# Two 2 MB weight transfers merged into one of 4 MB, in an expert loop of a streaming encoder layer

## The chip, the cores and the metric

One NeuronCore of a Trainium2 chip runs the whole program. The metric is the device time in microseconds. TensorE is called PE here, VectorE DVE, ScalarE ACT, GpSimd POOL and SyncE SP. PEld is TensorE's weight load, PEq and SPq are the sequencers of PE and SP. Experts are counted from 0 in the code: "expert 2" is the third of 32.

## The reference

One layer of a chunk-causal encoder, for 256 prompt tokens and 32 sample tokens with a cache. First comes a LayerNorm, one projection, a sparse attention and a pooling; they end some 180 us into the span and the change doesn't touch them. Then comes a mixture of 32 experts, in float32, and this is where the time goes:

```python
def _moe(h, w_router, b_router, w1, b1, w2, b2):
    ...
    out = jnp.zeros_like(xt)
    for e in range(N_EXPERTS):          # 32
        gu = xt @ w1[e] + b1[e]         # w1[e]: 1024 x 2048 float32, 8 MB
        gate = jnp.minimum(gu[:, :D_FF], SWIGLU_LIMIT)
        up = jnp.clip(gu[:, D_FF:], -SWIGLU_LIMIT, SWIGLU_LIMIT)
        act = (up + 1) * (gate * jax.nn.sigmoid(SWIGLU_ALPHA * gate))
        out = out + gates[:, e:e + 1] * (act @ w2[e] + b2[e])   # w2[e]: 1024 x 1024, 4 MB
```

Each token uses 4 of the 32 experts. All weights of all experts are read once, 12 MB per expert.

## The kernel before

The tokens that chose an expert are gathered into a block of 64 rows by one-hot matmuls, the expert's two products are made for that block, and the result is scattered back with the gates. Experts with more than 64 tokens run more blocks from the same weights. PE works through expert e in this order: the w1 products (`up_products`, L830), the combination of the last expert's results (L875, L804, L839), the first half of the w2 products (`down_products`, L855), a few small products, the second half of w2 (L855), and what prepares the next expert (L865, L868, L821).

Weights pass through a ring in SBUF, `ring[P, NSLOT, SLOT]`: 6 slots of 2 MB (128 partitions x 16 KB). Slots 0 to 3 hold w1 of one expert, slots 4 and 5 its w2. Both weights are laid out so that one partition takes 4 neighbouring rows of the matrix:

```python
w1_v = w1[0].rearrange("e (h p c) n -> e h p (c n)", h=2, c=4)
w1_t = ring[:, 0:4, :].rearrange("p s (k n) -> p (s k) n", k=2)
```

Half h of w1 is thus 128 runs of 32 KB in HBM. `w1_part(e, s)` takes the first or the second 16 KB of every run, so slots 0 and 1 are one half, slots 2 and 3 the other.

SP issues all of these transfers, in the order of the slots, with `load(e, s)` (L445 to L449): wait until `slot_free[s]` says that PE is done with the slot's last contents, then issue. The transfer adds 16 to `w_in_slot[s]` when it has landed. Experts 1 and 2 are written out, experts 3 to 30 are an SP loop (L454), and expert 31 is written out again, with its last slot in four transfers of 512 KB. Since all issues stand in one queue, a wait for a slot holds back the slots behind it.

On PE, `up_products` (L816 to L834) goes through 8 pieces k of w1, two per slot, 8 matmul instructions of PE per piece in the trace (16 per slot). Ahead of each even k it waits for `w_in_slot[k // 2]`, and after each odd k it adds 1 to `slot_free[k // 2]`. Experts 0 and 1 are written out on PE, experts 2 to 30 are a loop with a register as e (L962), expert 31 is written out. After expert 31's products the result is summed on PE (L970, L977, L985), normalised on DVE and ACT, and stored.

Of the kernel before, what the change touches and what calls it, by code (L numbers as in the profile page):

```python
# [38 lines left out]
def encoder_kernel(nc, ins, outs):  # L39
# [25 lines left out]
    NSLOT = 6  # L65
# [3 lines left out]
    with ExitStack() as ctx:  # L69
        def sb(name, shape, dt=F32):  # L70
            return ctx.enter_context(nc.sbuf_tensor(name, shape, dt))

        def sem(name):
            return ctx.enter_context(nc.semaphore(name))


        ring = sb("ring", [P, NSLOT, SLOT])
# [152 lines left out]
        w_in_slot = [sem(f"w_slot{s}") for s in range(NSLOT)]  # L230
# [48 lines left out]
        slot_free = [sem(f"slot_free{s}") for s in range(NSLOT)]  # L279
# [53 lines left out]
        def col(e):  # L333

            return slice(e, e + 1) if isinstance(e, int) else bass.ds(e, 1)


        w1_v = w1[0].rearrange("e (h p c) n -> e h p (c n)", h=2, c=4)
# [17 lines left out]
        def w1_part(e, s):  # L356

            return w1_v[e, s // 2, :, s % 2 * SLOT:(s % 2 + 1) * SLOT]
# [5 lines left out]
        def spot(k):  # L364

            return k % 4 * 2 + k // 4
# [12 lines left out]
        def _(sp):  # L379
# [65 lines left out]
            def load(e, s):  # L445

                src = w1_part(col(e), s) if s < 4 else w2_v[col(e), s - 4]
                sp.wait_ge(slot_free[s], e)
                sp.dma_start(ring[:, s, :], src.rearrange("e p n -> p (e n)")).then_inc(w_in_slot[s], 16)  # L449

            for e in range(1, 3):
                for s in range(NSLOT):
                    load(e, s)
            with sp.Fori(3, NE - 1) as e:  # L454
                for s in range(NSLOT):
                    load(e, s)
            for s in range(NSLOT - 1):
                load(NE - 1, s)
            sp.wait_ge(slot_free[5], NE - 1)
# [60 lines left out]
        def _(pe):  # L520
# [3 lines left out]
            def rows_to_tokT(ready):  # L524

                for t, (t0, n, _) in enumerate(tiles):
                    if t >= 1:
                        keep_warm(3)
                    pe.wait_ge(normed, t + 1)
                    for j in range(KT):  # L530
                        last = tr(ps[:, t * 2 + j // 4 if t < 2 else 4, (j % 4) * P:(j % 4) * P + n] if t < 2 else
                                  ps[:, 4, j * TS:(j + 1) * TS],
                                  rows[0:n, t, j:D:KT], ident[0:n, 0:n])
                        if t < 2 and j % 4 == 3:
                            last.then_inc(ready, 1)
                    if t == 2:
                        last.then_inc(ready, 1)
# [40 lines left out]
            for t, (t0, n, _) in enumerate(tiles):  # L578
                bank, at = (1, t * (P + KW)) if t < 2 else (2, 0)
                tr(ps[0:n, bank, at:at + P], kvT[:, t0:t0 + n], ident[:, :])  # L580
                last = tr(ps[0:n, bank, at + P:at + P + KW], kwT[0:KW, t0:t0 + n], ident[0:KW, 0:KW])
                if t >= 1:
                    last.then_inc(kvrow_ps, 1)
# [146 lines left out]
            def rows_to_ps(t, banks):  # L730

                _, n, _ = tiles[t]
                pe.wait_ge(ln_done, NT + t + 1)
                for j in range(KT):
                    dst = ps[:, banks[j // 4], (j % 4) * P:(j % 4) * P + n] if t < 2 \
                        else ps[:, banks[0], j * n:(j + 1) * n]
                    last = tr(dst, rows[0:n, t, j:D:KT], ident[0:n, 0:n])
                    if t < 2 and j % 4 == 3:
                        last.then_inc(h1T_ps, 1)
                if t == 2:  # L740
                    last.then_inc(h1T_ps, 1)
# [74 lines left out]
            def up_products(x, e, free):  # L816

                for c in range(2):
                    for g in range(2):
                        a = c * F + g * 512  # L820
                        mm(ps_gu[g * BLK:(g + 1) * BLK, c, :], sel[:, :], bias_parts[:, a:a + 512],  # L821
                           start=True, stop=False)
                for k in range(KT):
                    if k % 2 == 0:
                        pe.wait_ge(w_in_slot[k // 2], 16 * (e + 1))
                    w = w1_t[:, k]
                    for c in range(2):
                        for g in range(2):
                            a = c * F + g * 512
                            last = mm(ps_gu[g * BLK:(g + 1) * BLK, c, :], x[:, spot(k), :], w[:, a:a + 512],  # L830
                                      start=False, stop=(k == KT - 1))
                    if free and k % 2 == 1 and k < KT - 1:
                        last.then_inc(slot_free[k // 2], 1)
                return last  # L834
# [53 lines left out]
            def expert(e, last=False):  # L888
                more = pe.value_load(blocks_i[0:1, 0, col(e)], min_val=0, max_val=LAST_BLK - 1)
                with pe.If(more > 0):  # L890
                    base = pe.value_load(blocks_i[0:1, 1, col(e)], min_val=0, max_val=NE * LAST_BLK)
                    with pe.Fori(0, more) as i:
                        b = base + i
                        pe.wait_ge(xT_ready, e + 1)

                        pe.wait_ge(y_ready, e + 1)
                        gather_rows(x_pick, x_pick_ready, b + 1, x_x_rows, e)
                        turn_pick(x_pick, x_ps_g, col(e), x_giveT_done)
                        turn_x(x_gx_ready, b + 1, x_x_gathered)
                        pe.wait_ge(x_xT_ready, b + 1)  # L900
                        pe.wait_ge(sel_ready, e + 1)
                        up_products(x_xT, e, False).then_inc(x_gu_done, 1)
                        pe.wait_ge(x_giveT_ready, b + 1)
                        pe.wait_ge(x_h_ready, b + 1)
                        turn_h().then_inc(x_hT_done, 1)
                        pe.wait_ge(x_hT_ready, b + 1)
                        down_products(e, 0, False)
                        down_products(e, 1, False).then_inc(x_y_done, 1)
                        pe.wait_ge(x_y_ready, b + 1)
                        for t in range(NT):  # L910
                            x_combine(t, x_comb_done[t])
                            pe.wait_ge(x_acc_done[t], b + 1)
                pe.wait_ge(xT_ready, e + 1)
                pe.wait_ge(sel_ready, e + 1)
                if last:
                    start_sum(0)
                    start_sum(2)
                up_products(xT, e, True).then_inc(slot_free[3], 1)
                if last:
                    pe.wait_ge(y_ready, NE)  # L920
# [717 lines left out]
```

## Time and profile before

| what | value |
|---|---|
| time, median of 3 runs | 1137.19 us (1137.1 to 1140.32) |
| the profiled execution's own time | 1133.97 us |
| its span, first to last instruction | 1132.2 us |
| mean granted TensorE clock | 0.985 |
| PE busy | 1061.5 us, 94% of the span |
| DVE, ACT, POOL busy | 394.8, 194.4, 14.8 us |
| bytes moved | 421.91 MB, 373 GB/s over the span |

The span is that of one execution, and the device time around it is 1.8 us longer. PE's busy time counts an instruction until its modelled end, so 94% doesn't say that PE sets the end. The page splits the span in 40 slices of 28.3 us, about one expert each; the expert stage begins near slice 7. Its chain of work that ended last follows each step back to what released it, and it gives 45% to transfers into the ring and 44% to PE.

### The profile page before, as it was taken

What the parts mean: (1) busy time and instruction counts of PE and PEld (TensorE: products, weight loads), DVE (VectorE), ACT (ScalarE), POOL (GpSimd) and SP (SyncE); (2) the same over time, 40 slices, a digit from 0 to 9 for tenths busy, and PEclk for the clock granted to TensorE, in tenths of its full rate; (3) what the DMA queues carried; (4) which work ended last, traced back from release to release, by engine and by line L of the source; (5) the groups of instructions that cost most, each with busy time, mean ns of one, the idle gap of its engine ahead of it and who ended that gap; (6) DMA issues with size and microseconds to landing.
All of it is one profiled execution on the core that took longest, in us unless ns stands there. A gap on an engine that the chain in (4) does not pass through costs nothing.

```text
span 1132.2 us, 13880 instructions
## 1 busy us (share of the span) xinstructions
PE 1061.5 (94%) x5375; PEld 443.4 (39%) x5376; DVE 394.8 (35%) x679; ACT 194.4 (17%) x436; POOL 14.8 (1%) x25
## 2 busy tenths in 40 slices
PE   8989999989999999999999999999999999999995
PEld 7767565333333333333333333333333333333331
DVE  7683356322222222222222222222222222222224
ACT  3233210111111111111111111111111111111113
POOL 1003000000000000000000000000000000000000
PEclk9989997989999999999999999999999999999998
DMA  9750243989999999999999999999999999999992
GB/s 323 266 223 1 77 186 121 393 380 415 429 430 429 427 428 431 428 427 428 431 428 427 429 431 427 427 429 431 427 428 431 428 427 428 431 428 428 428 423 100
DMA packets 37633, 421.91 MB, mean 373 GB/s; under 512 B 6333, under 2 KB 6973, under 8 KB 13066
## 3 DMA queue, kind: packets, MB, share of 16 engines
q1 hardware_dynamic: 37418, 420.93, 88.7%
q10 hardware_dynamic: 192, 0.66, 0.2%
q8 instruction: 16, 0.26, 0.1%
q14 instruction: 7, 0.06, 0.0%
HBM read 420.11 MB, written 1.46 MB: 372 GB/s over the span
## 4 chain that ended last, share of the span: by engine, by line
DMA 45%; PE 44%; DVE 8%; issue 1%; ACT 1%; DVEq 0%; SPq 0%; ACTq 0%
DMA ring<-in_w_dram 45%; PE ps L830 20%; PE ps L855 7%; PE ps L563 4%; PE ps L677 3%; PE ps L875 1%; DVE area L1549 1%; PE ps L660 1%; PE ps L542 1%; DVE area L1540 1%; DVE area L1543 1%; DVE area L1536 1%; PE ps L777 1%; PE ps L813 1%; DVE area L1537 1%
## 5 line engine op out<-in xcount | busy, mean ns | idle before, releaser
L830 PE MATMUL ps<-ring,area 128*64 128x512 f32 x2048 | 454.9, 598 | 24.4 <-DMA ring<-in_w_dram 23.9
L830 PEld LDWEIGHTS ps<-ring,area 128*64 128x64 f32 x2048 | 143.0, 138 | 318.9 <-issue 259.5
L855 PE MATMUL ps<-ring,area 128*64 128x512 f32 x1024 | 231.9, 595 | 0.0
L1536 DVE TENSOR_SCALAR area<-ps 128x512 f32<-128x512 f32 x32 | 22.1, 691 | 381.5 <-PE ps L830 381.5
L1549 DVE TENSOR_TENSOR area<-area,ps 128x1024 f32<-128x1024 f32 (+1 forms) x93 | 112.9, 1214 | 52.2 <-PE ps L875 52.2
L855 PEld LDWEIGHTS ps<-ring,area 128*64 128x64 f32 x1024 | 69.8, 136 | 124.7 <-issue 122.3
L1170 ACT ACTIVATE area<-area 128x512 f32<-128x512 f32 x32 | 20.1, 630 | 493.4 <-DVE area L1536 493.4
L1528 DVE SCALAR_TENSOR_TENSOR y_sb<-ps,gcol,y_sb 64x512 fp32r<-64x512 f32 x62 | 46.5, 750 | 98.4 <-ACT y_sb L1142 98.0
L875 PE MATMUL ps<-y_sb,giveT 128*128 128x512 f32 x186 | 67.5, 444 | 11.9 <-DVE area L1549 11.9
L804 PE MATMUL ps<-area 128*64 128x512 bf16 x558 | 66.1, 382 | 1.1 <-DVE area L1463 1.1
L1142 ACT ACTIVATE y_sb<-ps,gcol 64x512 fp32r<-64x512 f32 x62 | 42.4, 683 | 92.4 <-PE ps L855 91.7
L563 PE MATMUL ps<-tokT,area 128*128 128x288 f32 (+1 forms) x224 | 58.2, 422 | 0.0
L563 PEld LDWEIGHTS ps<-tokT,area 128*128 128x128 f32 (+1 forms) x224 | 43.1, 194 | 14.0 <-issue 0.9
L1189 ACT COPY area<-ps 128x512 f32<-128x512 f32 x31 | 18.2, 587 | 154.4 <-PE ps L813 154.4
L875 PEld LDWEIGHTS ps<-y_sb,giveT 128*128 128x128 f32 x186 | 28.1, 191 | 42.1 <-issue 24.3
L804 PEld LDWEIGHTS ps<-area 128*64 128x64 bf16 x558 | 28.9, 109 | 34.7 <-issue 11.0
L677 PE MATMUL ps<-area,tokT 128*128 128x512 f32 (+1 forms) x96 | 35.2, 595 | 0.6 <-DVE tokT L1401 0.6
L1469 DVE CAST sel<-same_exp 96x64 bf16 (+1 forms) x32 | 6.1, 191 | 82.0 <-PE ps L855 82.0
L839 PE MATMUL ps<-ident,area 128*128 128x128 f32 x128 | 23.8, 308 | 6.4 <-DVE area L1543 6.4
L813 PEld LDWEIGHTS ps<-ident,tokT 128*128 128x128 f32 x124 | 17.3, 209 | 25.2 <-issue 25.2
L1463 DVE TENSOR_TENSOR area<-iota_slot,place 128x384 bf16<-128x384 f32 (+2 forms) x33 | 18.0, 546 | 23.7 <-issue 23.6
L839 PEld LDWEIGHTS ps<-ident,area 128*128 128x128 f32 x128 | 17.9, 208 | 21.4 <-DVE area L1543 21.3
(227 smaller groups left out, 619.9 us busy)
## 6 DMA issues: line engine op xcount, KB each, us to landing
ring<-in_w_dram SPq DMA_DIRECT2D x191, 2048.0 KB, 22.0
area<-in_w_o_dram SPq DMA_DIRECT2D x1, 4096.0 KB, 13.2
area<-in_w_in_dram SPq DMA_DIRECT2D x1, 2560.0 KB, 16.4
area<-in_w_in_dram SPq DMA_DIRECT2D x1, 2336.0 KB, 9.4
area<-in_w_in_dram SPq DMA_DIRECT2D x1, 2048.0 KB, 20.5
ring<-in_w_dram SPq DMA_DIRECT2D x4, 512.0 KB, 19.9
lnb<-in_ln_g_dram SPq DMA_DIRECT2D x3, 512.0 KB, 10.5
lnb<-in_ln_b_dram SPq DMA_DIRECT2D x3, 512.0 KB, 11.4
```

The source lines that it names most:

```text
L563: last = mm(ps[0:w, proj_bank(i), 0:TOK], w_in_sb[chunk][:, j, c0:c0 + w], tokT[:, j, :], start=(j == 0), stop=(j == KT - 1))
L677: last = mm(dst, tokT[:, k, t0:t0 + n], w_o_sb[:, k, half * 512:(half + 1) * 512], start=(start and k == ks[0]), stop=(stop and k == ks[-1]))
L804: last = mm(ps[g * BLK:(g + 1) * BLK, 2, :], one[:, t, 0, :], rows_b[:, t, part, g * 512:(g + 1) * 512], start=(t == 0 and part == 0), sto ...
L813: last = tr(ps[:, 2, c * P:(c + 1) * P], gx[:, c:512:4], ident[:, :])
L830: last = mm(ps_gu[g * BLK:(g + 1) * BLK, c, :], x[:, spot(k), :], w[:, a:a + 512], start=False, stop=(k == KT - 1))
L839: last = tr(dst[:, c * P:(c + 1) * P], h_sb[:, c:512:4], ident[:, :])
L855: last = mm(ps_y[g * BLK:(g + 1) * BLK, :], hT[:, c, h, :], w2_t[:, h, c, g * 512:(g + 1) * 512], start=False, stop=(h == 1 and c == 3))
L875: last = mm(dst[:, g, :], giveT[:, t * P:(t + 1) * P], y_sb[:, g * 512:(g + 1) * 512], start=True, stop=True)
L1142: nc.scalar.activation(y_sb[0:BLK, g * 512:(g + 1) * 512], ps_y[r, :], ACT.Copy, scale=gcol[r, :]).then_inc(done, 1)
L1528: ins = v.scalar_tensor_tensor(y_sb[BLK:P, g * 512:(g + 1) * 512], ps_y[r, :], gcol[r, :], y_sb[0:BLK, g * 512:(g + 1) * 512].bitcast(F32) ...
L1536: v.tensor_scalar(g_sb, ps_gu[:, 0, :], LIMIT, None, ALU.min).then_inc(gate, 1)
L1549: v.tensor_tensor(acc, acc, src[0:n, :, :], ALU.add).then_inc(done, 1)
```

## The change

A new `load_pair(e, s)` waits for slots s and s + 1, and fetches a whole 4 MB half of w1 in one transfer: 128 runs of 32 KB, into the two neighbouring slots, with one semaphore, that of slot s. It is used for both halves of w1 of experts 2 to 30. w2, and all weights of experts 0, 1 and 31, are loaded as before.

On PE the waits follow. Ahead of k = 0 and k = 4 the wait is the same, and it now stands for the whole half. Ahead of k = 2 and k = 6 there is a wait only in the experts that are written out, 0, 1 and 31. The semaphores of slots 1 and 3 count three loads in all, those of experts 0, 1 and 31.

```diff
-            for e in range(1, 3):
-                for s in range(NSLOT):
-                    load(e, s)
+            def load_pair(e, s):
+
+                sp.wait_ge(slot_free[s], e)
+                sp.wait_ge(slot_free[s + 1], e)
+                sp.dma_start(ring[:, s:s + 2, :], w1_v[col(e), s // 2, :, :].rearrange("e p n -> p (e n)"))\
+                    .then_inc(w_in_slot[s], 16)
+
+            for s in range(NSLOT):
+                load(1, s)
+            load_pair(2, 0)
+            load_pair(2, 2)
+            load(2, 4)
+            load(2, 5)
             with sp.Fori(3, NE - 1) as e:
-                for s in range(NSLOT):
-                    load(e, s)
+                load_pair(e, 0)
+                load_pair(e, 2)
+                load(e, 4)
+                load(e, 5)
             for s in range(NSLOT - 1):
                 load(NE - 1, s)
...
                 for k in range(KT):
-                    if k % 2 == 0:
+                    if k % 4 == 0:
                         pe.wait_ge(w_in_slot[k // 2], 16 * (e + 1))
+                    elif k % 4 == 2 and isinstance(e, int):
+
+                        pe.wait_ge(w_in_slot[k // 2], 16 * min(e + 1, 3))
```

SP's loop over experts 3 to 30, before (an ISA row is the wait ahead of the transfer under it; 128x4096 is 2 MB):

```order
L449 ISA [waits slot_free0]
L449 DMA ring<-in_w_dram 128x4096
L449 ISA [waits slot_free1]
L449 DMA ring<-in_w_dram 128x4096
L449 ISA [waits slot_free2]
L449 DMA ring<-in_w_dram 128x4096
L449 ISA [waits slot_free3]
L449 DMA ring<-in_w_dram 128x4096
```

and now:

```order
L455 ISA [waits slot_free1,slot_free0]
L455 DMA ring<-in_w_dram 128x8192
L455 ISA [waits slot_free3,slot_free2]
L455 DMA ring<-in_w_dram 128x8192
L449 ISA [waits slot_free4]
L449 DMA ring<-in_w_dram 128x4096
```

The four issues for w1 became two, and each stands behind the release of its second slot.

PE's loop over experts 2 to 30, the w1 products, before (w_slot0 is the semaphore `w_in_slot[0]`; an order row is a matmul of the program, which the trace shows as two instructions):

```order
L830 MATMUL ps<-ring,area 64x512 [waits w_slot0]
L830 MATMUL ps<-ring,area 64x512 x7
L830 MATMUL ps<-ring,area 64x512 [waits w_slot1]
L830 MATMUL ps<-ring,area 64x512 x7
L830 MATMUL ps<-ring,area 64x512 [waits w_slot2]
L830 MATMUL ps<-ring,area 64x512 x7
L830 MATMUL ps<-ring,area 64x512 [waits w_slot3]
L830 MATMUL ps<-ring,area 64x512 x7
```

and now (L830 has become L845):

```order
L845 MATMUL ps<-ring,area 64x512 [waits w_slot0]
L845 MATMUL ps<-ring,area 64x512 x15
L845 MATMUL ps<-ring,area 64x512 [waits w_slot2]
L845 MATMUL ps<-ring,area 64x512 x15
```

The products and their order are the same. Of four waits two are left, each for a whole half of w1.

## Rows read from the trace of the kernel before

**Rows 1.** The page: DMA share and GB/s in 40 slices, and two groups
```profile
DMA  9750243989999999999999999999999999999992
GB/s 323 266 223 1 77 186 121 393 380 415 429 430 429 427 428 431 428 427 428 431 428 427 429 431 427 427 429 431 427 428 431 428 427 428 431 428 428 428 423 100
...
ring<-in_w_dram SPq DMA_DIRECT2D x191, 2048.0 KB, 22.0
```

**Rows 2.** Waits, whole span: engine line, releaser: us in total, times, longest
```profile
PE ps L830 <- DMA ring<-in_w_dram: 23.9, 20, 1.2
```

**Rows 3.** Chain of work that ended last: start us, us, what
```profile
278.34 13.76 PE ps L830 x64
...
473.67 13.76 PE ps L830 x64
...
512.24 3.68 PE ps L830 x16
...
1044.68 25.47 DMA ring<-in_w_dram
...
1070.20 3.68 PE ps L830 x16
...
1087.47 3.65 PE ps L970 x8
1091.67 13.73 PE ps L830 x64
1110.82 6.90 PE ps L855 x32
```

**Rows 4.** PE's timeline, 541 to 572 us: start us, us, instructions [idle before]
```profile
541.63 3.65 PE L830 MATMUL ps<-ring,area 128*64 128x512 f32 x16 [1.25 <-DMA ring<-in_w_dram]
...
559.29 10.47 PE L830 MATMUL ps<-ring,area 128*64 128x512 f32 x48
571.00 1.51 PE L830 MATMUL ps<-ring,area 128*64 128x512 f32 x6 [1.24 <-DMA ring<-in_w_dram]
```

**Rows 5.** Windows of 1 us from 252 us: busy times, PEclk, DMA share, GB/s
```profile
252.00:253.00 1.00, 1.00 (x6) 0.41 (x4) 0.00 (x0) 0.00 (x0) 0.00 (x0) 0.70 0.23 98
253.00:254.00 1.00, 1.00 (x8) 0.31 (x4) 0.00 (x0) 0.00 (x0) 0.00 (x0) 1.00 0.00 0
254.00:255.00 1.00, 1.00 (x7) 0.32 (x5) 0.00 (x0) 0.00 (x0) 0.00 (x0) 1.00 0.00 0
255.00:256.00 1.00, 1.00 (x8) 0.45 (x6) 0.00 (x0) 0.00 (x0) 0.00 (x0) 1.00 1.14 262
```

**Rows 6.** SP's timeline near 219 and 254 us, and L449's durations in ns
```profile
219.53 3.76 SPq L449 DMA_DIRECT2D ring<-in_w_dram  x2
...
254.06 3.76 SPq L449 DMA_DIRECT2D ring<-in_w_dram  x2
...
L449 SPq DMA_DIRECT2D ring<-in_w_dram x185: 328/333/356, 188.7 to 1082.5; - x185
```

**Rows 7.** DMA between 500 and 1000 us: packets, and issues with KB each
```profile
DMA packets 14719, 214.23 MB, mean 428 GB/s; under 512 B 1644, under 2 KB 1644, under 8 KB 1644
...
ring<-in_w_dram SPq DMA_DIRECT2D x103, 2048.0 KB, 22.6
```

**Rows 8.** Windows with runs of 2336 B, 4 KB, 16 KB: last column GB/s
```profile
6.00:10.00 4.00, 3.28 (x23) 2.90 (x22) 3.42 (x11) 2.76 (x4) 0.00 (x0) 1.00 1.04 394
66.00:74.00 8.00, 4.92 (x30) 4.20 (x31) 7.12 (x28) 2.70 (x4) 0.00 (x0) 0.86 1.02 413
541.63:1070.20 528.57, 495.86 (x2521) 177.80 (x2521) 152.66 (x198) 77.98 (x162) 0.00 (x0) 1.00 1.01 429
```

## The prediction

> **What bounds the kernel now.** I read the page first, then the waits, the chain that ended last, and then windows of the stretches in which the change acts. The page shows TensorE busy and the DMA rate flat at 427 to 431 GB/s from about 280 us to nearly the end, with one kind of transfer behind it: 2 MB pieces of weights into the ring [rows 1]. The waits say which of the two gives way: PE's matmuls of w1 stood still 20 times for a transfer, 23.9 us in all, 1.2 us at most [rows 2]. The chain shows when. From the fourth to the eleventh expert it is PE alone, 7 experts from 278.34 to 473.67 us, 27.90 us each. From 512.24 to 1070.20 us it is a ladder of "25.5 us transfer, 3.68 us of L830": 19 experts in 557.96 us, 29.37 us each, six transfers of 4.894 us [rows 3]. So the DMA queue bounds the middle. PE's timeline of one such expert shows the place: PE waits only before its last 16 w1 products (slot 3), 1.2 us, and the 48 before it go through in 10.47 us [rows 4]. From the landing of expert 30's slot 3 (1070.15 us) to the end the chain holds no transfer of weights: it is PE's again [rows 3].
>
> Why does the ladder not start earlier? The ring once ran full. While PE is at expert 2's first slot the queue has nothing to do: 0 GB/s from 253 to 255 us, data again from 255 us [rows 5], after the issue at 254.06 us that waits for slot 0 of expert 2; the next follows 3.42 us later, at about 257.5 us (the view shows two issues in 3.76 us, and one lasts 0.33; 3.76 - 0.33 = 3.43, and L830 needs 13.76 / 4 = 3.44 per slot; I take 3.42) [rows 3, 6]. From there to expert 30 the queue never rests. The end is therefore: restart of the queue, plus the time of the bytes, plus what PE does after the last landing that it waited for.
>
> **The change, term by term.** 58 pairs of 2 MB transfers become 58 of 4 MB, in experts 2 to 30. The loads of experts 0, 1 and 31 stay.
>
> *Restart of the queue: +3.42 us.* The pair of expert 3 needs slots 0 and 1 of expert 2 free, so it is issued where slot 1's load is issued now, 3.42 us after slot 0's [rows 6]. The queue is empty there, so all of it is lost. Expert 2's own first pair is also issued later (slots 0 and 1 of expert 1 are freed at 219.53 and 3.42 us later [rows 6]), but whatever that costs is swallowed by the idle stretch of 253 to 255 us [rows 5] and costs nothing; without that idle stretch it would cost up to 3.4 us.
>
> *Can the queue run dry again?* The tightest place is the next one: expert 4's pair waits for expert 3's slot 1, at 278.34 + 6.88 = 285.2 us (half of 13.76 [rows 3]), plus about 1.2 us from issue to data (254.06 to 255 and a bit [rows 5, 6]), 286.4 us. The queue's work for expert 3 would last from 258.7 us for 29.2 us, to 287.9 us. It is fed 1.5 us before it is empty, and each further expert adds 29.2 - 27.9 = 1.3 us. I take nothing. In the ladder the second pair is issued as soon as PE is done with the last one, and then the queue still holds about 12 us of work.
>
> *Packets: -4.0 us.* Each of the 16 DMA engines takes 8 rows of a transfer. Between 500 and 1000 us there are 14719 packets, 1644 of them tiny, for 103 transfers [rows 7]: 16 tiny ones and 127 of 16 KB per transfer. With runs of 2336 bytes the queue reached 394 GB/s, with runs of 4 KB 413, with 16 KB 429 [rows 8]. Per engine these are 94.9 ns, 158.7 ns and 611.1 ns per run. The two longer ones give 7.9 ns per run that doesn't grow with its bytes, the shortest and the longest give 9.0. I take 8.4. A merged pair has 8 runs and one tiny packet fewer per engine: 67 ns for the runs, up to 8 for the tiny one, 72 ns taken. Times 56 pairs (expert 2's two lie ahead of the idle stretch): 4.0 us. No row shows a run of 32 KB. The bounds are: nothing at all if the run travels as two packets; and all that isn't bytes in the two transfers, 2 x (4.894 - 4.826) = 0.136 us (4.826 being 8 x 16384 bytes at the 27.16 bytes/ns between the 4 KB and the 16 KB rows), 7.6 us for 56. I stay close to the middle, since the three run lengths lie on one line.
>
> A rule of the Trainium skill prices this lower: "DMA: Bandwidth & Descriptors", section on why small descriptors are slow, has about three cycles fixed per packet, and with the 850 MHz that it gives for the fabric that would be 3.5 ns and 1.8 us in all, so a sum of +5.1. The 394 GB/s of the short runs [rows 8] speak against it.
>
> *The last wait: +3.44 us.* Now slots 2 and 3 of expert 30 land one after the other, and PE has done slot 2's 16 products when slot 3 arrives; 3.68 us of products follow the landing [rows 3]. With one semaphore for both, PE starts the 32 products at the landing of the pair: a quarter of 13.76 us more [rows 3]. In the middle of the ladder this costs nothing. After a pair's landing PE has 7.1 us of products and about 14.1 us of other work (27.9 - 13.8), is then 21.2 us on, and the next first pair landed at about 19.5; its 6.9 us bring PE to 28.1, and it waits a little over 1 us for the second pair at 29.2. The wait is the one of today, one slot earlier. Only at the end, where no further landing covers it, PE stays 3.44 us behind: the products of L970, the products of expert 31 and the tail follow on PE [rows 3], and expert 31's single slots are there in time (slot 3 at 1070.2 + 29.4 - 0.6 = 1099, needed at 1091.67 + 2.9 + 10.3 = 1104.9).
>
> *SP and PE sequencers: 0.* Two issues of 0.33 us and two waits fewer per expert, on queues that wait anyway.
>
> Sum: +3.42 - 4.0 + 3.44 = **+2.9 us**. The profiled execution took 1133.97 us (span 1132.2), 3.2 us below the median of 1137.19; I put the sum on the median: **1140.1 us**, 0.25% more. About 0.3% (3.4 us) is what a measurement of this kernel can tell from no change.
>
> **The rivals.** *A. The run is cut in two (0.17).* If 32 KB go out as two 16 KB packets, only the tiny packet is saved, at most 56 x 8 ns = 0.4 us. The sum is then +6.5, **1143.7 us**. For it: no packet here is longer than 16 KB. Against: nothing shows a limit. *B. Long transfers gain more than their packets, the other side (0.12).* If the byte rate itself rises with the run, the two delays are paid back when a pair saves more than (3.42 + 3.44) / 56 = 0.12 us, and the kernel is measurably faster from 0.18 us on; at 0.24 us per pair (2.5% of a pair's 9.79 us) it is 6.6 us faster, **1130.6 us**. Against: the whole time that isn't bytes is 0.136 us per pair by [rows 3, 8], and three run lengths lie on one line. In the far case the ladder vanishes and PE's 23.9 us of waits [rows 2] are the ceiling of the gain. The Trainium skill's page "DMA: Bandwidth & Descriptors" has a rule this way: its fit gives each transfer about 2 us beside its bytes, which for 58 transfers would be far past that ceiling. The ladder's 4.894 us per 2 MB leaves no such 2 us in a queue that is kept full [rows 3]. *C. The fixed time per run is about half of what I read (0.08)*, because the windows of short runs hold starts of transfers too: 2.0 us saved, **1142.0 us**. *D. The queue runs dry once or twice where I have 1.5 us to spare (0.07)*: each time up to a microsecond, **1141.5 us** and above.
>
> **How the numbers follow.** My forecast has 0.56, with 1138 to 1142 of its own, and since its middle lies 0.5 us inside the bound, a fourth of that counts as slower: 0.41 same, 0.14 slower, 0.01 faster. A gives 0.16 slower and 0.01 same, C 0.07 and 0.01, D 0.05 and 0.02, B 0.11 faster and 0.01 same. Rounded, faster 0.12, same 0.46, slower 0.42. The range runs from 1135.0, which leaves out most of B, to 1144.5, which holds A and most of the scatter of the runs.
>
> **What would show it.** In the changed profile: per pair 16 x 9 = 144 packets fewer, 8352 for all 58; the ladder at 29.2 us per expert; the idle stretch near 253 us longer by 3.4 us; 32 products of L845 after the last landing instead of 16; the ladder starting at about expert 7 instead of 11. I am wrong if the ladder's step is 29.35 us (A) or below 29.0 (B), if the queue has holes after 260 us (D), or if the stretch from the last landing to the end isn't 3.4 us longer.

## The result

The median of the changed kernel is 1140.12 us (20 runs, 1136.26 to 1143.51), that of the kernel before 1137.14 us (20 runs, 1133.75 to 1140.42). The ratio is 1.0024 with a 95% interval of 1.0013 to 1.0036: 2.7 us slower, between 1.5 and 4.1. The interval leaves out zero, though 2.7 us stays under the 3.4 us that the prediction took as the least a measurement can tell from no change. The forecast was 1140.1 us. The profiled execution took 1138.47 us with a span of 1136.7 us, 4.5 us more than the one of before.

The page of the changed kernel, the lines on the DMA and its issues:

```profile
DMA  9750243898999999999999999999999999999991
GB/s 322 264 223 1 77 171 120 357 415 369 431 430 432 430 430 440 427 427 438 427 429 437 426 431 435 426 432 434 426 432 434 426 434 432 426 434 432 424 420 49
DMA packets 29281, 421.90 MB, mean 371 GB/s; under 512 B 5405, under 2 KB 6045, under 8 KB 12138
...
ring<-in_w_dram SPq DMA_DIRECT2D x58, 4096.0 KB, 20.3
ring<-in_w_dram SPq DMA_DIRECT2D x75, 2048.0 KB, 18.2
```

There are 58 transfers of 4 MB, and 29281 packets; the page of before has 37633. The difference, 8352, is 58 x 144: a run of 32 KB is one packet. Slices of 426 and 434 GB/s stand where 427 to 431 stood [rows 1]. Most likely that is only how the longer packets are booked, whole in one slice or the next: the row of 260 us below has a DMA share of 1.69 in a single microsecond.

The chain of work that ended last (start us, us, what), which answers to [rows 3]:

```profile
280.01 13.76 PE ps L845 x64
...
399.16 7.11 PE ps L845 x32
...
1049.31 21.86 DMA ring<-in_w_dram
1071.22 7.11 PE ps L845 x32
...
1091.93 3.65 PE ps L985 x8
1096.13 13.73 PE ps L845 x64
...
1115.29 6.90 PE ps L870 x32
```

The step of the ladder is (1071.22 - 399.16) / 23 = 29.22 us, 29.37 before [rows 3]. 32 products follow each landing instead of 16. The first landing that PE waits for is that of expert 7, not expert 11.

PE's timeline of one such expert, against [rows 4]:

```profile
545.29 7.09 PE L845 MATMUL ps<-ring,area 128*64 128x512 f32 x32 [1.10 <-DMA ring<-in_w_dram]
...
566.38 7.03 PE L845 MATMUL ps<-ring,area 128*64 128x512 f32 x32
574.51 7.09 PE L845 MATMUL ps<-ring,area 128*64 128x512 f32 x32 [1.09 <-DMA ring<-in_w_dram]
```

It is one wait of 1.1 us, as before, one slot earlier.

The queue's idle stretch in expert 2, windows of 1 us with GB/s in the last column, against [rows 5], and SP's issue that ends it, against [rows 6]:

```profile
256.00:257.00 1.00, 1.00 (x6) 0.30 (x4) 0.00 (x0) 0.00 (x0) 0.00 (x0) 1.00 0.58 246
257.00:258.00 1.00, 1.00 (x8) 0.35 (x6) 0.00 (x0) 0.00 (x0) 0.00 (x0) 1.00 0.08 33
258.00:259.00 1.00, 1.00 (x8) 0.41 (x6) 0.00 (x0) 0.00 (x0) 0.00 (x0) 1.00 0.04 16
259.00:260.00 1.00, 1.00 (x6) 0.30 (x4) 0.00 (x0) 0.00 (x0) 0.00 (x0) 1.00 0.00 0
260.00:261.00 1.00, 1.00 (x8) 0.35 (x6) 0.00 (x0) 0.00 (x0) 0.00 (x0) 1.00 1.69 492
```

```profile
259.22 0.36 SPq L455 DMA_DIRECT2D ring<-in_w_dram  x1
```

The prediction expected this idle stretch to be 3.4 us longer, and it isn't. What the DMA share lacks to 1 adds up to 3.3 us here (256 to 260 us), and to 3.3 us before (251 to 255 us); in the second profiles of both kernels (7 and 8 below) it is 5.4 and 4.7 us. Expert 2's own pairs are late as well, so the queue also ran empty later. The delay has to be read from the issue.

The issue came at 259.22 us, 5.16 us later than the 254.06 of before [rows 6]. Not all of it is the change's: expert 2's products ran 248.20 to 264.20 us before and 251.06 to 265.86 after (rows of both chains below). Measured back from their end, the issue stood 10.14 us ahead before and 6.64 us ahead now. The change's part is 3.5 us.

```profile
248.20 16.00 PE ps L830 x64
```

```profile
251.06 14.80 PE ps L845 x64
```

Two readings free the comparison of what happens ahead of the loop. The **stretch** runs from the start of expert 3's w1 products to the start of the products behind expert 30's last landing, the **tail** from there to the end of the span. Before: 791.86 and 62.0 us. After: 1071.22 - 280.01 = 791.21, and 65.5 us. The sum is 2.8 us more, where 2.9 was forecast: -0.65 for restart and packets together, +3.5 for the last wait. The rest of the 4.5 us between the two spans (1.67 us) was there when expert 3 began.

### The profile page after: what moved, and what is told of

It reads as the page before. It is cut to its first block, busy times and chain, and to the rows that moved or that the text cites. A ratio compares the mean times of both kernels' runs of the same rounds, so it can differ in the third digit from the quotient of the medians.

```text
span 1136.7 us, 13768 instructions
## 1 busy us (share of the span) xinstructions
PE 1063.0 (94%) x5375; PEld 445.6 (39%) x5376; DVE 394.6 (35%) x679; ACT 194.4 (17%) x436; POOL 14.8 (1%) x25
## 2 busy tenths in 40 slices
DMA packets 29281, 421.90 MB, mean 371 GB/s; under 512 B 5405, under 2 KB 6045, under 8 KB 12138
## 4 chain that ended last, share of the span: by engine, by line
DMA 46%; PE 44%; DVE 7%; issue 1%; ACT 1%; SPq 0%; DVEq 0%; ACTq 0%
DMA ring<-in_w_dram 46%; PE ps L845 24%; PE ps L870 5%; PE ps L575 4%; PE ps L689 3%; PE ps L672 1%; PE ps L554 1%; PE ps L890 1%; DVE area L1564 1%; PE ps L789 1%; PE ps L639 1%; PE ps L985 0%; DVE area L1555 0%; DVE area L1558 0%; PE ps L825 0%
## 5 line engine op out<-in xcount | busy, mean ns | idle before, releaser
L845 PE MATMUL ps<-ring,area 128*64 128x512 f32 x2048 | 453.3, 596 | 26.2 <-DMA ring<-in_w_dram 25.9
L845 PEld LDWEIGHTS ps<-ring,area 128*64 128x64 f32 x2048 | 144.0, 138 | 318.1 <-issue 265.4
## 6 DMA issues: line engine op xcount, KB each, us to landing
area<-in_w_o_dram SPq DMA_DIRECT2D x1, 4096.0 KB, 13.3
```

## The experiments

All are compared with runs of the kernel before on the same chip. A ratio is the time over that of the kernel before, with its 95% interval. Numbers 7 and 8 are unchanged kernels, for a second profile. The readings of all of them stand in the table at the section's end.

**1. Only PE's waits coarser.** The kernel before, with

```diff
-                    if k % 2 == 0:
+                    if k % 4 == 0:
                         pe.wait_ge(w_in_slot[k // 2], 16 * (e + 1))
+                        pe.wait_ge(w_in_slot[k // 2 + 1], 16 * (e + 1))
```

> The kernel before (single 2 MB transfers), with only PE's waits coarsened: ahead of slots 0 and 2 it waits for both slots of the half. Three readings of the profile are used in all these runs: the step of the ladder (29.37 us before, 29.22 after); the stretch from the start of expert 3's w1 products to the last landing that PE waits for, in expert 30 (791.8 us before, 791.2 after), which earlier stages don't touch; and from there to the end (62.0 before, 65.5 after). My theory (three terms: restart +3.4, packets -4.1, last wait +3.4): step 29.37, stretch 791.8, tail 65.4, time +3.4 us over before. Rival 1 (the waits move more than the end, because PE stalls in every expert): step above 29.4. Rival 2 (a coarser wait costs nothing, the tail of the changed kernel grew for another reason): tail 62.0, time as before.

Measured: ratio 1.0018 (1.0002 to 1.0034), step 29.37, tail 65.4. The ladder keeps its step and the tail alone grows by one slot's products, so both rivals fall. The stretch is 794.1, not 791.8. In this execution PE stood still for only 0.42 us at the entry of its loop, where the profile of before has 3.73; expert 2's products took 13.75 us at full clock and expert 3 began 5 us earlier. The queue had no idle stretch, so its bytes set the time from there on, and an earlier start of expert 3 only lengthens the stretch. Whether the edit has a part in the short standstill isn't known: the only other short one (1.43 us) is in run 3, whose PE program also has two waits in a row, and the other ten profiles have 3.7 to 5.0 us. The last landing is 2.85 us earlier than before. The chain and the windows of GB/s of this run:

```profile
245.37 13.75 PE ps L831 x64
273.27 13.76 PE ps L831 x64
...
1045.26 21.95 DMA ring<-in_w_dram
1067.35 7.10 PE ps L831 x32
```

```profile
252.00:254.00 2.00, 2.00 (x12) 0.84 (x10) 0.00 (x0) 0.00 (x0) 0.00 (x0) 1.00 1.07 459
254.00:256.00 2.00, 2.00 (x12) 0.76 (x10) 0.00 (x0) 0.00 (x0) 0.00 (x0) 1.00 0.94 401
```

**2. Only SP's waits coarser.** The kernel before, where experts 2 to 30 issue two single transfers behind both waits:

```diff
+            def load_two(e, s):
+                sp.wait_ge(slot_free[s], e)
+                sp.wait_ge(slot_free[s + 1], e)
+                for r in (s, s + 1):
+                    sp.dma_start(ring[:, r, :], w1_part(col(e), r).rearrange("e p n -> p (e n)")).then_inc(w_in_slot[r], 16)
```

> The kernel before with only SP's waits coarsened in experts 2 to 30: the 2 MB transfers of slots 0 and 1 are both issued when slot 1 is free, those of slots 2 and 3 when slot 3 is; PE's waits as before. My theory: the idle stretch of the queue in expert 2 grows by one slot's products, so step 29.37, stretch 791.8 + 3.4 = 795.2, tail 62.0, time +3.4 us over before. Rival 1 (the late issue is hidden, the stretch of the changed kernel is explained by a smaller gain of the packets): stretch 791.8, time as before. Rival 2 (the queue also runs dry in later experts): stretch 797 or more.

Measured: ratio 1.0034 (1.0019 to 1.0049), stretch 1075.66 - 280.21 = 795.4, tail 62.0, step 29.36. These are the forecast's numbers, and both rivals fall: the restart costs 3.6 us, once (3.2 against the stretch of the second profile of before).

```profile
280.21 13.76 PE ps L843 x64
...
1021.46 24.80 DMA ring<-in_w_dram
1050.82 24.79 DMA ring<-in_w_dram
1075.66 3.68 PE ps L843 x16
```

**3. More packets, as many transfers.** The changed kernel, where each half goes in two transfers of 2 MB, each with 8 KB of both slots. PE waits for both semaphores ahead of each half (its lines are left out here):

```diff
+                for q in range(2):
+                    r = slice(q * SLOT // 2, (q + 1) * SLOT // 2)
+                    sp.dma_start(ring[:, s:s + 2, r],
+                                 w1_v[col(e), s // 2, :, :].rearrange("e p (h n) -> p (e h) n", h=2)[:, :, r])\
+                        .then_inc(w_in_slot[s + q], 16)
```

> The changed kernel with the same waits for both slots on SP and PE, but each 4 MB half goes as two 2 MB transfers of 8 KB runs in place of one with 32 KB runs. As many transfers as before, twice the packets of before. My theory (8.4 ns per packet and engine, nothing per transfer but its tiny packet): 16 packets more per half than before at 8.4 ns are 0.134 us, so the step is 29.37 + 0.27 = 29.63, the stretch 791.8 + 3.4 + 28 x 0.27 = 802.8, the tail 65.4, the time +14.4 us over before. Rival (what the merge saves is a cost of the transfer, not of the packet): step 29.37, stretch 795.2, tail 65.4, time +6.9 us over before.

Measured: ratio 1.0117 (1.0093 to 1.0140), 13.3 us over before where 14.4 were expected, median 1149.11 us, step (1081.35 - 339.69) / 25 = 29.67, stretch 804.5, tail 65.4. A cost of the transfer would have left the step at 29.37, so that rival falls. 32 packets more per engine and expert cost 29.67 - 29.37 = 0.30 us, 9.4 ns each, where 8.4 was taken. That excess, 28 x 0.03 us, is half of the 1.7 us by which the stretch is longer than expected. The other half was not looked into; as in run 1 the standstill at the loop's entry was short (1.43 us) and the queue had no idle stretch, which lengthened the stretch there too.

```profile
276.82 13.76 PE ps L846 x64
...
339.69 7.10 PE ps L846 x32
...
1030.17 21.37 DMA ring<-in_w_dram
1059.85 21.36 DMA ring<-in_w_dram
1081.35 7.10 PE ps L846 x32
```

**4. The last expert with pairs taken out.** The changed kernel, with expert 30 written out behind PE's loop:

```diff
+        PAIR_A, PAIR_B = 2, 29
+        paired = [False]
...
-            with sp.Fori(3, NE - 1) as e:
+            with sp.Fori(3, PAIR_B + 1) as e:
...
+            for e in range(PAIR_B + 1, NE - 1):
+                for s in range(NSLOT):
+                    load(e, s)
...
-                    elif k % 4 == 2 and isinstance(e, int):
+                    elif k % 4 == 2 and not paired[0]:
 
-                        pe.wait_ge(w_in_slot[k // 2], 16 * min(e + 1, 3))
+                        n = e + 1 - (PAIR_B + 1 - PAIR_A) if isinstance(e, int) and e > PAIR_B else e + 1
+                        pe.wait_ge(w_in_slot[k // 2], 16 * n)
...
-            with pe.Fori(2, NE - 1) as e:
+            paired[0] = True
+            with pe.Fori(PAIR_A, PAIR_B + 1) as e:
+                expert(e)
+            paired[0] = False
+            for e in range(PAIR_B + 1, NE - 1):
                 expert(e)
```

> The changed kernel with pairs in experts 2 to 29 only; expert 30 is loaded in 2 MB pieces and written out on PE behind the loop, with a wait per slot. My theory: the last wait's term goes, so tail 62.0; 27 experts with pairs behind the restart in place of 28: stretch 791.8 + 3.4 - 27 x 0.146 = 791.3; time 0.5 us under before (about 3 us under the changed kernel). Rival 1 (the tail grew for another reason than the wait): tail 65.4, time +2.9 over before. Rival 2 (code written out behind the loop makes PE wait for its instructions, up to 4 us as at the loop's entry): tail 63 to 66 with an idle stretch of PE that no transfer ends.

Measured: ratio 1.0013 (1.0000 to 1.0025). My number was missed: the time from the start of expert 3 to the end is 855.25 us, 1.4 us under the changed kernel and not 3.4. Nor did PE stand still at the expert written out (rival 2). The chain shows that PE waits for nothing in expert 30:

```profile
1018.50 21.86 DMA ring<-in_w_dram
1040.41 7.11 PE ps L852 x32
...
1061.66 13.76 PE ps L852 x64
```

After expert 29's landing PE owes 3.44 us, as after every pair. Expert 30's slot 3 would be there at 1040.4 + 29.4 = 1069.8, and its 3.68 us end at 1073.5; PE got to that point at 1075.4. An expert that the queue sets gives back only 29.37 - 27.90 = 1.5 us, the wait that PE would have had. I had treated the debt as gone with one single expert.

**5. Three single experts.** As 4, with experts 28 to 30 single and written out:

```diff
-        PAIR_A, PAIR_B = 2, 29
+        PAIR_A, PAIR_B = 2, 27
```

> As the changed kernel, with pairs in experts 2 to 27, and experts 28, 29 and 30 loaded in 2 MB pieces and written out on PE. With expert 30 alone single, PE was still 2 us late: after a pair's landing it owes 3.44 us, and it gains back only 29.37 - 27.90 = 1.47 us per expert that the queue sets. My theory: three single experts give back all of it, so a single landing is waited for again in expert 29 or 30, and the tail is 62.0; stretch from expert 3's w1 products to the last slot of expert 30: 791.8 + 3.4 - 25 x 0.146 = 791.6; time 0.2 us under before, some 3 us under the changed kernel. Rival (what remained with expert 30 alone is a cost of the written-out code): still 1.5 us or more over that, with no transfer waited for in expert 30.

**6. Pairs in experts 10 to 27 only.** As 5, and PE and SP have a loop of their own for experts up to 9:

```diff
-        PAIR_A, PAIR_B = 2, 27
+        PAIR_A, PAIR_B = 10, 27
...
+            with pe.Fori(2, PAIR_A) as e:
+                expert(e)
```

> Pairs in experts 10 to 27 only: two loops on PE and on SP (experts 2 to 9 single, 10 to 27 pairs), experts 28 to 30 written out. My theory: no restart term, because by expert 10 the queue has more than 6 us of work left when a pair is issued, and no last wait; what is left is the packets: 18 x 0.146 = 2.6 us under before, faster than both kernels. The ladder's step is 29.22 in the pairs. Rival 1: the second loop's entry stops PE for about 4 us, as the first does, and the queue then runs dry near expert 10: 0 to 3 us over that. Rival 2: the queue isn't the bound where I think it is, and the time is that of before.

Measured: 5 has a ratio of 1.0044 (1.0027 to 1.0060), 6 of 1.0039 (1.0022 to 1.0057), 5.0 and 4.4 us slower than before, where 0.2 and 2.6 us less were expected. The chains show a wait of PE for nothing that they name ("issue"), at the code of an expert written out, after which the first products are slow. In 5 it is expert 30, the third one behind the loop:

```profile
1062.48 3.53 issue
1066.01 1.06 PE ps L839 x4
1067.07 14.75 PE ps L852 x64
```

and in 6 experts 28 and 29:

```profile
1005.30 1.82 issue
1032.96 3.56 issue
```

In 6, in addition, the 32 products behind the second loop's first landing took 8.81 us instead of 7.11, with a granted clock of 0.83 over 10 us, so for about a third of them at 1.2 GHz, the lower of the two levels, and not at 2.4:

```profile
485.48 8.81 PE ps L852 x32
```

```profile
480.00:490.00 10.00, 7.72 (x30) 2.31 (x28) 0.00 (x0) 0.00 (x0) 0.00 (x0) 0.83 0.94 401
```

So these two couldn't judge the theory: they add PE code, and PE's standstills at it cost more than the merge saves. (Run 4 adds such code too, for one expert, and had none in its profile.) They left open whether mixing pairs and single pieces has a price of its own.

**7 and 8. The two kernels once more, for a second profile each.**

> The changed kernel once more, for a second profile. In its profile PE stood still for 3.96 us at the entry of its loop (expert 2) for no reason that the profile shows, and ran at half clock behind it; in two of the experiments that stall was 1.4 us or absent. If the stall belongs to the execution, it differs here, and the idle stretch of the queue differs with it; if it belongs to the code, it is 3.96 us again. The ladder's step (29.22) and the tail (65.5) are the same in both cases.

> The kernel before once more, for a second profile. The stall at the loop's entry was 3.73 us there, the idle stretch of the queue about 3.8 us in all. If the stall belongs to the execution, it differs here. Step 29.37 and tail 62.0 in both cases.

The stall ahead of expert 2 was 4.94 us in the changed kernel (3.96 in its first profile) and 4.75 in the kernel before (3.73 in its first). So it varies by about 1 us from one execution to the next, and is there in both kernels. The step and the tail don't move with it, and the stretch hardly does: steps 29.22 and 29.37, tails 65.4 and 62.0, stretches 791.36 and 792.23. The changed kernel is 2.5 us longer from expert 3 on in this pair of profiles, 2.8 in the first.

**9. Pairs in experts 7 to 27, PE's program untouched.** The kernel before with another SP program; PE keeps a wait per slot, and SP raises the second slot's semaphore itself:

```diff
+            def load_pair(e, s):
+
+                sp.wait_ge(slot_free[s], e)
+                sp.wait_ge(slot_free[s + 1], e)
+                sp.dma_start(ring[:, s:s + 2, :], w1_v[col(e), s // 2, :, :].rearrange("e p n -> p (e n)"))\
+                    .then_inc(w_in_slot[s], 16)
+                sp.sem_inc(w_in_slot[s + 1], 16)
...
+            with sp.Fori(3, 7) as e:
+                for s in range(NSLOT):
+                    load(e, s)
+            with sp.Fori(7, 28) as e:
+                load_pair(e, 0)
+                load_pair(e, 2)
+                load(e, 4)
+                load(e, 5)
+            for e in range(28, NE - 1):
+                for s in range(NSLOT):
+                    load(e, s)
```

> In the last two experiments PE stood still for 3.5 us at the code of an expert written out behind the loop, and in the one with two loops it ran at half clock behind the second entry too. Here PE's program is that of the kernel before, word for word: experts 2 to 30 in one loop, a wait per slot. Only SP differs: pairs in experts 7 to 27, where SP itself adds 16 to the second slot's semaphore. My theory: no restart term (by expert 7 the queue has some 6 us of work left at a slot's release, 3.4 of them are used up), no last wait (experts 28 to 30 single give back 3 x 1.47 of 3.44 us), packets 21 x 0.146: 3.1 us under before, faster than both. Stretch from expert 3's w1 products to the last landing, in expert 30: 3.1 us under that of before at an equal stall; tail 62.0. Rival 1 (what the two experiments lost is a cost of mixing pairs and single pieces, not of PE's code): 0.5 to 4 us over before again. Rival 2 (the queue runs dry near expert 7): an idle stretch of the queue near 390 us.

**10. The same, with pairs to expert 30.**

> As the run before it in this call, with pairs in experts 7 to 30. Of the three terms two are left: 24 x 0.146 = 3.5 us less for packets, 3.44 us more for the last wait. My theory: time as before (0.1 us under it), tail 65.4, stretch 3.5 us under that of before. Rival (the last wait costs only what the landing of expert 31's slots leaves): tail below 64.

Measured: 9 has a median of 1134.62 us, ratio 0.9977 (0.9962 to 0.9992), 2.6 us faster than before (0.9 to 4.3), and so, by the ratios, faster than both kernels. 10 has a ratio of 0.9987 (0.9972 to 1.0001). The stretch of 9 is 788.7 us, 3.1 under before, and its tail 62.0; that of 10 is 788.5, and its tail 65.5. Stretches and tails are as expected. The time of 10 was to be that of before less 0.1 us; measured are 1.5 us less, and the interval (3.2 less to 0.1 more) has room for both. The three rivals of these runs fall: mixing costs nothing, and no idle stretch shows near 390 us (429 GB/s from 380 to 410). In 9 PE waits for a single slot in expert 30 again, its debt paid:

```profile
281.11 13.76 PE ps L846 x64
...
959.82 21.87 DMA ring<-in_w_dram
...
1044.68 25.11 DMA ring<-in_w_dram
1069.83 3.68 PE ps L846 x16
```

and in 10 it doesn't:

```profile
281.94 13.76 PE ps L843 x64
...
1048.55 21.85 DMA ring<-in_w_dram
1070.44 7.11 PE ps L843 x32
```

| run | step, us | stretch, us | tail, us | expert 3 to the end, us | ratio to before |
|---|---|---|---|---|---|
| before | 29.37 | 791.9 | 62.0 | 853.9 | 1 |
| changed | 29.22 | 791.2 | 65.5 | 856.7 | 1.0024 |
| 1, PE waits for two | 29.37 | 794.1 (hardly a stall) | 65.4 | 859.5 | 1.0018 |
| 2, SP waits for two | 29.36 | 795.4 | 62.0 | 857.5 | 1.0034 |
| 3, runs of 8 KB | 29.67 | 804.5 | 65.4 | 870.0 | 1.0117 |
| 4, expert 30 single | 29.21 | | | 855.3 | 1.0013 |
| 5, experts 28 to 30 single | 29.21 | | | 857.7 | 1.0044 |
| 6, pairs 10 to 27 | 29.21 | | | 859.0 | 1.0039 |
| 7, changed again | 29.22 | 791.4 | 65.4 | 856.8 | |
| 8, before again | 29.37 | 792.2 | 62.0 | 854.3 | |
| 9, pairs 7 to 27 | 29.22, 29.37 | 788.7 | 62.0 | 850.7 | 0.9977 |
| 10, pairs 7 to 30 | 29.22 | 788.5 | 65.5 | 854.0 | 0.9987 |

Stretch and tail of runs 4 to 6 are left empty, since no transfer is waited for there in expert 30. The second step of 9 is that of its single experts 28 to 30.

## Why the prediction was right

- **The bound.** The queue bounds the middle, in steps of 29.37 us, and PE the tail. Right: the changed ladder moves with the packets alone, and coarser waits of PE (1) leave its step alone.
- **Restart, +3.42 us.** Right. Run 2 has this term alone: 3.6 us in the stretch (795.4 against 791.9). It was said that expert 2's own late pair costs nothing. That holds: the queue still ran empty in expert 2 (0 GB/s from 259 to 260 us), and PE waited for no transfer there. But the sign that was to show the restart, an idle stretch 3.4 us longer, didn't come, and the prediction could have seen it from its own text. The late pair of expert 2 puts off the start of the idle stretch by as much as the late pair of expert 3 puts off its end. Only the end counts for the time: the issue stands 3.5 us later against PE's products.
- **No later hole in the queue.** Right: the step is even from expert 7 on, and the time ahead of it holds none either. From the issue that restarts the queue to the last landing that PE waits for there are 1070.15 - 254.06 = 816.1 us before and 1071.17 - 259.22 = 812.0 now. The 4.1 us less are the packets' 4.1, with nothing left for rival D.
- **Packets, -4.0 us.** Right to 0.1. The measured step is 0.146 us shorter, 73 ns per pair where 72 was taken, 4.1 us over 56 pairs. Rival A (the run cut in two) falls with the count of packets. Rival B needed 180 ns per pair, rival C had about half of what was read. The fit that the prediction names beside rival B, about 2 us per transfer, stands on the Trainium skill's page "DMA: Bandwidth & Descriptors", section on the anatomy of one DMA, for transfers that GpSimd issues; these are SP's, and the ladder's step of 29.22 us for 12 MB leaves no such 2 us in them. The rule of the Trainium skill, "DMA: Bandwidth & Descriptors", section on why small descriptors are slow, of about three cycles per packet would have given an estimated 32 ns per pair; this case's runs show 73 for the merge, and 9.4 ns per packet at 8 KB. The measurement decides against the rule's size here, not against its kind: the cost is one per packet, as run 3 shows.
- **Last wait, +3.44 us.** Right: the tail is 65.5 instead of 62.0, and run 1 has it alone (65.4). What the prediction said of its place ("only at the end") was right for the changed kernel. The step I drew from it for experiment 4, that one single expert would take it away, was wrong: the debt is paid off at 1.5 us per expert.
- **Where luck helped.** The forecast hit the median to 0.02 us. Its terms were good to some tenths, and the medians themselves are uncertain by more than a microsecond. The profiled execution was 4.5 us longer than that of before, which by itself would have looked like a miss; 1.67 us of it was already there at expert 3.

## What to carry to other kernels

In a stage where a full transfer queue sets the pace, a transfer of twice the size saved only the fixed time of packets, here because its runs are twice as long and so half as many, and it costs one piece's time twice: once where the queue has run empty and waits for a slot, and once where the last landing is followed by work. Merge in the middle, where the queue has work left at every issue, and leave the first few and the last few single; how many at the end is the debt divided by what an expert gives back (here 3.44 / 1.5, so three). Do it on the issuing engine alone, since new code on the computing engine can cost more than the merge saves.

## What the runs showed of the hardware

- Packets of 32 KB: 8 per engine and 4 MB transfer, 73 ns less per pair than 16 packets of 16 KB and a second transfer. Packets of 8 KB cost 9.4 ns each more (run 3). Between 2.3 and 32 KB the time of a packet is close to a line in its bytes: 94.9, 158.7 and 611.1 ns at 2.3, 4 and 16 KB [rows 8], and by the steps of the ladders an estimated 310 ns at 8 KB and 1213 at 32.
- PE stood still at the first entry of its loop, with weights and inputs there, for 3.73 and 4.75 us in the kernel before and 3.96 and 4.94 in the changed one; in run 3 it was 1.43 us, in run 1 0.42. Where it stood still for 3.7 us or more, expert 2's products then took 14.7 to 16.2 us instead of 13.76: in the profile of before the granted clock was 0.50, the lower level, from 246 to 252 us, after PE had stopped at 243.41. This lengthens the queue's idle stretch in expert 2. How much of the scatter of 7 us between runs of one kernel comes from it isn't known.
- The standstill ends with a packet of another DMA queue, which the page calls "instruction": 16 packets of 16 KB in the kernel before and in the changed one, 23 in run 5 and 25 in run 6, which have more PE code (the first line below is that of the kernel before, the second that of run 6; packets, MB, share of the 16 engines).

```profile
q8 instruction: 16, 0.26, 0.1%
```

```profile
q8 instruction: 25, 0.41, 0.2%
```

One such packet lies at the loop's entry in every profile. Narrow windows of the DMA view give its start to 0.1 us:

| profile | PE stops, us | packet starts, us | PE's next instruction, us | packet to instruction, us |
|---|---|---|---|---|
| before | 243.41 | 244.5 | 247.13 | 2.6 |
| 8, before again | 247.07 | 249.1 | 251.82 | 2.7 |
| changed | 246.04 | 247.3 | 250.00 | 2.7 |
| 7, changed again | 247.22 | 249.5 | 252.16 | 2.7 |
| 3, runs of 8 KB | 246.87 | 245.5 | 248.30 | 2.8 |
| 1, PE waits for two | 244.33 | 242.0 | 244.75 | 2.8 |

The last column is 2.6 to 2.8 us in all twelve profiles, and the packets at 1063.4 us in run 5 and 1033.8 us in run 6 stand 2.6 and 2.7 us ahead of the end of the standstills shown above. So PE goes on a fixed time after this packet starts, which reads as PE waiting for its instructions, and the standstill is long where the packet starts late. Nothing here shows what makes it start late or early, and no run tried it.
